# Stacking the two parts of the meta keys' softmax weights in one product

## What was changed

The meta values get a second copy, high and low halves, at partitions 32 to 47 of their block. VectorE writes the low part of the meta keys' weights not into the tile of low parts but into partitions 32 to 47 of the tile of high parts, and the low parts of the other blocks as before in a pass of its own. P then takes for the meta block one product over partitions 0 to 47 (16 to 31 meet zeros among the values).

```diff
@@ -884,6 +884,9 @@
 TENSOR_STEPS, SCALAR_STEPS, VECTOR_STEPS = steps(TENSOR_ORDER), steps(SCALAR_ORDER), steps(VECTOR_ORDER)
 WO_PIECES = KD
 
+
+LOW_META = 32
+
 SUMS_BEFORE = 5
 LAST_SUMS_AT = len(TURNED) - 2
 GATE = T // 4
@@ -927,6 +930,7 @@
         gate_in, weighted, gated, sums_set = (sem("b_" + n) for n in ("gate_in", "weighted", "gated", "sums_set"))
         gate_out = own.gate_out
         block = ctx.enter_context(nc.Block())
+        low_meta, both_meta = slice(LOW_META, LOW_META + META), slice(0, LOW_META + META)
         raw_v_blocks = raw_v.rearrange("p (b d) -> p b d", d=VH)
 
         half = lambda n: slice(64 * (n % 2), 64 * (n % 2) + 64)
@@ -1090,8 +1094,10 @@
                 pool.wait_ge(raw_v_in, 48 * h + 16 * min(h - 1, WO_PIECES))
                 if h >= 2:
                     pool.wait_ge(pv_done, PRODUCTS_PER_HEAD * (h - 1))
+                nc.gpsimd.tensor_tensor(v[low_meta, h % 2, 0, 0:VH], raw_v_blocks[0:META, 0], zero[0:META, 0:1].to_broadcast([META, VH]), ALU.add)
                 hi_then(nc.gpsimd.tensor_tensor(v[0:META, h % 2, 0, 0:VH], raw_v_blocks[0:META, 0], zero[0:META, 0:1].to_broadcast([META, VH]), ALU.add))
                 hi_then(round_hi(nc, v[:, h % 2, 1:, 0:VH], raw_v_blocks[:, 1:], zero))
+                nc.gpsimd.tensor_tensor(v[low_meta, h % 2, 0, VH:], raw_v_blocks[0:META, 0], v[0:META, h % 2, 0, 0:VH].bitcast(F32), ALU.subtract)
                 hi_then(nc.gpsimd.tensor_tensor(v[0:META, h % 2, 0, VH:], raw_v_blocks[0:META, 0], v[0:META, h % 2, 0, 0:VH].bitcast(F32), ALU.subtract))
                 nc.gpsimd.tensor_tensor(v[:, h % 2, 1:, VH:], raw_v_blocks[:, 1:], v[:, h % 2, 1:, 0:VH].bitcast(F32), ALU.subtract).then_inc(v_split, 1)
                 pool.wait_ge(v_split, h)
@@ -1119,6 +1125,7 @@
         def _(act):
             act.wait_ge(sums_set, 4)
             nc.scalar.activation(v[:, 0, 1:, 0:VH], raw_v_blocks[:, 1:], ACT.Copy).then_inc(first_hi, 1)
+            nc.scalar.activation(v[low_meta, 0, 0, 0:VH], raw_v_blocks[0:META, 0], ACT.Copy)
             nc.scalar.activation(v[0:META, 0, 0, 0:VH], raw_v_blocks[0:META, 0], ACT.Copy).then_inc(first_hi, 1)
             for letter, n in SCALAR_STEPS:
                 if letter == "E":
@@ -1194,8 +1201,12 @@
                     pe.wait_ge(pt_split, LAST_TURNED[n] + 1)
                     blocks = blocks_of(u, x)
                     for c, (k0, keys, vb) in enumerate(blocks):
+                        if keys == META:
+                            part = slice(0, unit_width(u))
+                            nc.tensor.matmul(ob[:, part], v[both_meta, h % 2, vb, :], turned(pt_hi, n, u, len(blocks))[both_meta, c, part], start=True, stop=False)
+                            continue
                         end = n in UNIT_ENDS and c == len(blocks) - 1
-                        part = slice(P if end else 0, 2 * P + META if keys == META and u == 0 else 2 * P)
+                        part = slice(P if end else 0, 2 * P)
                         nc.tensor.matmul(ob[:, part], v[:, h % 2, vb, :], turned(pt_hi, n, u, len(blocks))[:, c, part], start=(x == 0 and c == 0), stop=False)
                         last = nc.tensor.matmul(ob[:, part], v[:, h % 2, vb, :], turned(pt_lo, n, u, len(blocks))[:, c, part], start=False, stop=end)
                     last.then_inc(pv_done, 1)
@@ -1212,6 +1223,7 @@
             nc.vector.memset(tb[:, :, :, :], 0.0).then_inc(tb_set, 1)
             dve.wait_ge(first_hi, 2)
             nc.vector.tensor_tensor(v[:, 0, 1:, VH:], raw_v_blocks[:, 1:], v[:, 0, 1:, 0:VH].bitcast(F32), ALU.subtract).then_inc(first_split, 1)
+            nc.vector.tensor_tensor(v[low_meta, 0, 0, VH:], raw_v_blocks[0:META, 0], v[0:META, 0, 0, 0:VH].bitcast(F32), ALU.subtract)
             nc.vector.tensor_tensor(v[0:META, 0, 0, VH:], raw_v_blocks[0:META, 0], v[0:META, 0, 0, 0:VH].bitcast(F32), ALU.subtract).then_inc(first_split, 1)
 
             def inverse_sums(h):
@@ -1248,7 +1260,12 @@
                     nb, rows = len(tile_blocks(u, j, x)), tile_tokens(j)[1]
                     hi, lo = (turned(pt, g, u, nb)[:, :, tile_columns(u, j)] for pt in (pt_hi, pt_lo))
                     dve.wait_ge(pt_hi_done, n + 1)
-                    nc.vector.tensor_tensor(lo, tb[:, n % 2, 0:nb, 0:rows], hi.bitcast(F32), ALU.subtract).then_inc(pt_split, 1)
+                    first = 1 if x == 0 else 0
+                    if first:
+                        last = nc.vector.tensor_tensor(hi[low_meta, 0], tb[0:META, n % 2, 0, 0:rows], hi[0:META, 0].bitcast(F32), ALU.subtract)
+                    if nb > first:
+                        last = nc.vector.tensor_tensor(lo[:, first:], tb[:, n % 2, first:nb, 0:rows], hi[:, first:].bitcast(F32), ALU.subtract)
+                    last.then_inc(pt_split, 1)
                 else:
                     w = unit_width(n)
                     dve.wait_ge(o_copied, n + 1)
```

## What the kernel has to compute

```python
key_chunk = jnp.concatenate([jnp.zeros((N_META,), jnp.int32), frame_chunk])
def attend(qn, qr, q_chunk):
    s = (jnp.einsum('bqhd,bkhd->bhqk', qn, k_nope)
         + jnp.einsum('bqhr,bkr->bhqk', qr, k_rope)).astype(jnp.float32) * scale
    mask = key_chunk[None, :] <= q_chunk[:, None]
    s = jnp.where(mask[None, None], s, NEG_INF)
    p = jax.nn.softmax(s, axis=-1).astype(v.dtype)
    return jnp.einsum('bhqk,bkhd->bqhd', p, v)
```

## The kernel as it stood

| what | value |
|---|---|
| time, median of 3 runs (lowest to highest) | 2639.36 us (2637.79 to 2640.61) |
| the profiled execution: time, span | 2637.41 us, 2635.6 us |
| granted clock of TensorE, mean | 0.992 |
| busy: PE, DVE, ACT, POOL | 2559.2, 1919.0, 1447.7, 436.2 us |
| products with the high / low parts (L1199 / L1200), mean of one | 1280 x 293 ns / 1280 x 281 ns |
| low parts (L1251), mean of one; idle of VectorE before them | 784 x 564 ns; 50.2 us |
| transposes (L1182), mean of one; idle of TensorE before them | 2448 x 272 ns; 12.0 us, 6.5 us of it for L1251 |

### Profiler output for the unedited kernel

One profiled execution on the slowest core, in us unless ns is written; L12 is line 12 of the kernel. 1 busy time (PEld: TensorE's weight loads), 2 busy tenths in 40 slices (PEclk: granted clock), 3 DMA queues, 4 the chain that ended last, 5 costly groups with the idle time before them and its releaser, 6 DMA issues. The chain is left out here.

```text
span 2635.6 us, 48070 instructions
## 1 busy us (share of the span) xinstructions
PE 2559.2 (97%) x17333; PEld 2407.8 (91%) x17333; DVE 1919.0 (73%) x3899; ACT 1447.7 (55%) x3540; POOL 436.2 (17%) x206
## 2 busy tenths in 40 slices
PE   6999999999999999999999999999999999999998
PEld 6899999999999999999999996888999999999887
DVE  5556761129999888898889886688888666666766
ACT  4433332238888888888888881124445445444310
POOL 1000000012455444444444410000000000000000
PEclk8999999999999999999999999999999999999999
DMA  4645454312233334333333316764554543553443
GB/s 150 198 147 193 146 161 131 111 47 49 51 83 82 84 84 94 86 79 75 83 75 80 77 53 174 207 205 164 207 179 170 197 157 133 180 191 136 137 146 112
DMA packets 245282, 337.06 MB, mean 128 GB/s; under 512 B 86387, under 2 KB 182531, under 8 KB 232515
## 3 DMA queue, kind: packets, MB, share of 16 engines
q1 hardware_dynamic: 227218, 325.61, 41.5%
q10 hardware_dynamic: 17840, 8.52, 1.1%
HBM read 224.54 MB, written 108.98 MB: 127 GB/s over the span
## 5 line engine op out<-in xcount | busy, mean ns | idle before, releaser
L1251 DVE TENSOR_TENSOR b_pt_lo<-b_transposed,b_pt_hi 128x384 fp32r<-128x384 f32 (+4 forms) x784 | 429.1, 564 | 50.2 <-ACT b_pt_hi L1148 46.8
L1148 ACT ACTIVATE b_pt_hi<-b_transposed 128x384 fp32r<-128x384 f32 (+4 forms) x784 | 382.1, 501 | 123.6 <-PE b_transposed L1182 113.9
L1135 ACT ACTIVATE ground<-b_ring,ground 128x384 f32<-128x384 f32 (+7 forms) x784 | 435.6, 560 | 19.4 <-DVE ground L1241 11.3
L1236 DVE TENSOR_REDUCE ground<-b_ring 128x1 f32<-128x384 f32 (+7 forms) x784 | 409.6, 528 | 31.8 <-PE b_ring L45 18.4
L1182 PE MATMUL b_transposed<-identity,ground 128*128 128x128 f32 (+2 forms) x2448 | 380.3, 272 | 12.0 <-DVE b_pt_lo L1251 6.5
L1199 PE MATMUL b_o_ps<-b_pt_hi,b_v 128*128 128x256 f32 (+2 forms) x1280 | 335.0, 293 | 0.7 <-DVE b_pt_lo L1251 0.7
L1182 PEld LDWEIGHTS b_transposed<-identity,ground 128*128 128x128 f32 (+2 forms) x2448 | 280.2, 135 | 60.1 <-issue 27.6
L1200 PE MATMUL b_o_ps<-b_pt_lo,b_v 128*128 128x256 f32 (+2 forms) x1280 | 313.4, 281 | 0.0
L43 PE MATMUL b_ring<-region 128*128 128x384 f32 (+7 forms) x784 | 301.5, 385 | 3.7 <-DVE b_transposed L1212 2.4
L43 PE MATMUL p_banks<-p_x_hi,big 128*128 128x258 f32 x896 | 254.5, 284 | 9.9 <-DVE big L581 8.5
L45 PE MATMUL b_ring<-region 128*128 128x384 f32 (+7 forms) x784 | 259.2, 331 | 0.0
(11 more groups left out here) (214 smaller groups left out, 6342.6 us busy)
## 6 DMA issues: line engine op xcount, KB each, us to landing
ground<-x_a SPq DMA_DIRECT2D x23, 1032.0 KB, 5.8
ground<-w_conv SPq DMA_DIRECT2D x32, 512.0 KB, 3.8
c_tiles<-w_conv SPq DMA_DIRECT2D x32, 512.0 KB, 4.0
c_ln<-weight_sums SPq DMA_DIRECT2D x16, 1024.0 KB, 7.8
c_tiles<-weight_sums SPq DMA_DIRECT2D x16, 1024.0 KB, 7.0
weight_sums<-c_tiles SPq DMA_DIRECT2D x9, 1024.0 KB, 3.9
keys<-ground SPq DMA_DIRECT2D x64, 129.0 KB, 5.4
queries<-ground SPq DMA_DIRECT2D x64, 129.0 KB, 2.8
```

Source lines behind the costliest of these rows:

```text
L1135: nc.scalar.activation(p[0:rows, n % PSLOTS, 0:w], banks[0:rows, n % RING, 0:w], ACT.Exp, bias=nmax[0:rows, tile % 8:tile % 8 + 1], accum_ ...
L1148: nc.scalar.activation(turned(pt_hi, g, u, nb)[:, :, tile_columns(u, j)], tb[:, n % 2, 0:nb, 0:rows], ACT.Copy).then_inc(pt_hi_done, 1)
L1236: ins = nc.vector.tensor_reduce(top, bank[0:rows, 0:w], AX, ALU.max, negate=(chunks == 1))
L1251: nc.vector.tensor_tensor(lo, tb[:, n % 2, 0:nb, 0:rows], hi.bitcast(F32), ALU.subtract).then_inc(pt_split, 1)
```

## Timing with the edit

Slower: a run takes 2.3% more time than it did.

The changed kernel takes 2697.01 us in the median (2695.16 to 2699.54) against 2638.57 us for the kernel before: 58.4 us more, ratio 1.0229, 95% interval 1.0217 to 1.0241. The profiled execution took 2699.54 us, its span is 2697.8 us, the mean granted clock 0.993. The attention stage carries the difference: the last copy of its accumulator starts at 1649 us, where the kernel before was at 1587 us.

A forecast was written before the change was run, and what follows sets the result against it. The prediction took TensorE to bound the attention stage: 2639.4 us before, less 15.4 us for removed products, plus 5 us given back to VectorE's longer passes, made 2629 us, range 2620 to 2641 us.

The forecast's parts named there:

- the prediction's slower case: Attention stage: the longer VectorE pass holds TensorE up at each of the 256 tiles; 2639.4 - 15.4 + 39 = 2663 us.
- most of this is absorbed: Low parts of 256 tiles: VectorE's two passes add 39 us at most, mostly taken up by some 100 us idle.
- a third of the saving: Start of a head, short units crowded: TensorE waits for VectorE to free a transposed bank; 5 us go back.
- 48 rows instead of 128 I expect to change nothing: Product with the meta keys that stays on TensorE: fewer rows were to cost or save nothing.
- The saving: Attention stage, TensorE: 128 products with the meta keys removed at 0.12 us each, 15.4 us.
- the first step: Attention stage: TensorE is the bound, so what it no longer does comes off the end, 15.4 us.
- the small copies on ScalarE and GpSimd: One more ScalarE copy at the start and two small GpSimd passes per head have room; no time added.

## Review

### Why the prediction was wrong

The forecast was 2629 us with a range of 2620 to 2641 us; the time is 2697.01 us. It is also above 2663 us, the prediction's slower case, in which the product that is gone saves its 15 us and the added passes cost all of their 39 us.

**The main cause: the new pass of VectorE writes to other partitions than it reads, and neither it nor the pass behind it overlaps the one in front.** With the changed kernel's one product put back to 128 rows, the time was still 1.0150 times that of before, 40 us of the 58.4 us. Two further kernels were the kernel before with one product of 128 rows with the meta keys and with both passes of VectorE, the low parts of the meta keys' weights left out of the result. With the first pass writing to the partitions that it reads, the time was 0.9991 times that of before; moving that one output from partitions 0 to 15 to partitions 32 to 47 made it 1.0159 times. In the traces, a reduction of 384 columns, the first and the second pass start 0.48 and 0.21 us apart when all stay in place, 0.56 and 0.29 us when the first is moved: 0.16 us for each of the 256 tiles that have two passes, 256 x 0.16 us = 41 us. The whole of it reached the end: a head, measured from one to the next of ScalarE's copies of the accumulator, took 64.37 us where it took 61.74 us in place, 2.63 us more, and 16 x 2.63 us = 42 us. The Trainium skill, VectorE: DVE Perf Modes, section "Two Vector instructions with no wait between them", says that an instruction is held until all earlier ones have finished when its output starts in another group of 32 partitions than the last output to that memory. The trace agrees, and by that rule the second pass, which goes back to partition 0, is held too, as its 0.29 us show.

**The step that fell: "most of this is absorbed".** The prediction put the two passes at 39 us if durations add, and let some 100 us of idle time of VectorE swallow all but 5 us. Both sizes were wrong. Against the kernel with one product and one pass (61.44 us per head), the passes with the move cost 2.93 us per head, 47 us. The sum of durations took overlap for something that could only make them cheaper; but the one pass that they replace overlapped its neighbours (one of 512 columns lasts 685 ns, and the next instruction starts 0.61 us after it in the median of 240), and the new ones do not. And the idle time is an average. In the kernel before, units 0, 1, 2 and 7 of the eight units of 256 queries in a head show no wait of VectorE of over 0.15 us for another engine; such waits, 4.0 us per head, all lie in units 3 to 6, at a few places. The prediction saw that VectorE runs without a gap at the start of a head and sized this at a third of the saving. The moved pass lengthened every unit, by 0.11 to 0.65 us, units 3 to 6 by 0.22 to 0.32 us each. The waits there were not used up: they are 3.27 us per head with both passes in place and 3.21 us with the first moved. What keeps them was not isolated. Two passes in place cost 0.30 us per head: VectorE's room was there for the second pass, not for the lost overlap.

**The step "48 rows instead of 128 I expect to change nothing" fell too.** With one 48-row product in place of the two in the kernel before and VectorE untouched, the time was 1.0100 times that of before, 27 us more; with 96 rows in the same place it was 0.9991 times, with 128 rows 1.0004 times. In the changed kernel 48 rows in place of 128 make the ratio 1.0229 in place of 1.0150, some 20 us. Before the load of the 48-row product's weights there is 0.17 us without a load on TensorE (median of 128), the product starts late, and so do the two products behind it: 0.95 us from three transposes to the second product with frames, where 96 and 128 rows take 0.56 us. That is 0.39 us for each of 128 products, three times what the removed product was worth. Against the kernel with one product of 128 rows, all of it shows in units 4 to 6 (0.38 us a unit), 0.22 to 0.25 us in units 1 to 3, and 0 and 0.11 us in units 0 and 7. So of 128 x 0.39 us = 50 us some 27 us reached the end. The Trainium skill, TensorEngine Tiling (Array Packing), section "Tiling Modes", lists modes of 128, 64 and 32 rows and says under "Key Properties" that a change of mode drains TensorE. That 48 rows cost and 96 do not fits this, but no record here names the mode.

**The saving was priced rightly by the rows and did not arrive.** A product less is 0.12 us of TensorE. With 128 of them gone and nothing else changed, units 4, 5 and 6 became 0.11 to 0.12 us shorter each, the other five at most 0.01 us, 0.38 us per head instead of 0.96 us. So the first step, that what TensorE no longer does comes off the end, held in three units of eight. TensorE's busy share of 99% (129.00 of 130 us) did not show it. Even 16 x 0.38 us = 6 us did not reach the time (ratio 1.0004). In its trace and in that of before, every second head is longer than the median head, with a gap of TensorE at one place. This adds 20 us in all in that kernel and 10 us in the kernel before. Two of the gaps there, of 3.15 and 5.09 us, came with a granted clock of 0.54 from 861 to 868.5 us and of 0.51 from 991 to 998 us, at the lower of its two levels (1.2 GHz) for nearly all of these stretches; in the trace of before it was 0.50 from 988.8 to 992.2 us, after a gap of 1.81 us. What sets the gaps stays open.

**What held:** the small copies on ScalarE and GpSimd cost nothing. The kernel with the moved pass and without them is as slow (64.37 us per head) as the changed kernel with 128 rows, which has them.

The parts overlap: by heads, the passes add 2.93 us (64.37 - 61.44 us, with the moved pass), the 48 rows 1.96 us (63.40 - 61.44 us), the saving takes 0.38 us, which makes 4.51 us, and the changed kernel has 65.82 - 61.82 = 4.00 us. 16 x 4.00 us = 64 us, where 58.4 us were measured; the longer heads, every second one, add 6 us in the trace after where they add 10 us in that of before.

### What to carry to other kernels

Before packing operands into other partitions to save a product, look at what the packing pass does to its neighbours: here a pass of 0.28 us that moved its output by 32 partitions cost 0.16 us more than the same pass in place, for itself and the one behind it. A product of few rows among full ones was dearer than the full product, and zero rows up to 96 or 128 cost nothing. Durations that overlap can't be added or subtracted to price a pass; take the distances between starts. Idle time of a second engine is no reserve as an average: here half of the units had no wait of over 0.15 us, and in the other half the waits stayed while the units got longer.

### What was not expected of the hardware

A product of 48 rows was no cheaper than one of 128, and it and its neighbours took 0.39 us longer in each place; one of 96 rows took nothing. VectorE's passes overlap by about 0.08 us when outputs stay in the same partitions (0.21 us from the first pass to the second), and not when they move (0.29 us). The kernel before shows the same at one place of its own, and no kernel without it was timed: the addition of the two halves writes to partitions 64 to 127 in odd units, and reads one of the halves there. VectorE in the kernel before, an odd unit's addition (1031.22) and an even one's (1034.76):

```profile
1031.22 0.42 DVE L1257 TENSOR_TENSOR ground<-b_o_ps,ground 64x256 f32<-64x256 f32 x1
1031.67 0.56 DVE L1236 TENSOR_REDUCE ground<-b_ring 128x1 f32<-128x384 f32 x1
...
1034.56 0.28 DVE L1251 TENSOR_TENSOR b_pt_lo<-b_transposed,b_pt_hi 128x128 fp32r<-128x128 f32 x1
1034.76 0.43 DVE L1257 TENSOR_TENSOR ground<-b_o_ps,ground 64x272 f32<-64x272 f32 x1
1035.12 0.54 DVE L1236 TENSOR_REDUCE ground<-b_ring 128x1 f32<-128x384 f32 x1
```

The next instruction starts 0.45 us after the addition of 256 columns in the odd unit, and 0.36 us after that of 272 columns in the even one. It is so in all heads where a row maximum follows: 0.03 us behind the end of the addition in units 3 and 7, some 0.07 us ahead of it in units 0, 2 and 4.
